# Sixteen experts in column-half pairs with unsplit f32 weights

**Trace summary.** How to read it: one execution, slowest core, us unless ns; L and a number is a source line. 1 busy time by engine, 2 the same in 40 slices (tenths; PEclk the granted TensorE clock), 3 DMA queues, 4 the chain that set the end, 5 groups by cost and what they waited for, 6 DMA issues and landing times.

```text
span 1545.5 us, 21597 instructions
## 1 busy us (share of the span) xinstructions
PE 1520.3 (98%) x8734; PEld 1333.3 (86%) x8734; DVE 1132.8 (73%) x1650; ACT 887.3 (57%) x1355; POOL 44.6 (3%) x83
## 2 busy tenths in 40 slices
PE   8999999999999999999999999899999999999997
PEld 7888899888889888898988888799999888888885
DVE  7567676666757666577686566778887888989997
ACT  6456464455545554457556455455556667777774
POOL 0000000000000000000220000000001100000000
PEclk9999999999999999999999999999999999999999
DMA  9645554564554655453457545355433769999993
GB/s 352 264 169 189 187 191 164 195 241 176 189 207 164 218 190 191 168 174 123 150 191 265 205 177 182 108 194 196 160 137 137 281 238 371 354 345 343 368 365 121
DMA packets 49050, 333.83 MB, mean 216 GB/s; under 512 B 5680, under 2 KB 5936, under 8 KB 10544
## 3 DMA queue, kind: packets, MB, share of 16 engines
q1 hardware_dynamic: 47216, 321.50, 56.7%
q10 hardware_dynamic: 1728, 10.88, 1.8%
HBM read 331.31 MB, written 1.05 MB: 215 GB/s over the span
## 4 chain that ended last, share of the span: by engine, by line
PE 94%; DVE 4%; ACT 1%; POOL 1%; issue 0%; DMA 0%; DVEq 0%; SPq 0%; ACTq 0%
PE psw L515 61%; PE psy L515 31%; PE psw L518 2%; DVE wlo L1782 1%; DVE x L1867 0%; POOL r L2582 0%; DVE xs L1791 0%; DVE x L1880 0%; DMA raw<-in_ws 0%; ACT whi L1214 0%; ACT gb L1323 0%; DVE r L1849 0%; POOL rstd L2540 0%; DVE r L2488 0%; DVE ar L2038 0%
## 5 line engine op out<-in xcount | busy, mean ns | idle before, releaser
L1782 DVE TENSOR_TENSOR wlo<-raw,whi 128x1024 fp32r<-128x1024 f32 (+2 forms) x552 | 635.0, 1198 | 94.5 <-ACT whi L1214 89.9
L515 PE MATMUL psw<-xs,whi 128*128 128x512 f32 (+2 forms) x2400 | 655.3, 347 | 7.0 <-DVE wlo L1782 6.9
L1214 ACT ACTIVATE whi<-raw 128x1024 fp32r<-128x1024 f32 (+2 forms) x552 | 535.4, 1030 | 9.0 <-PE psy L515 6.6
L515 PE MATMUL psw<-xs,wlo 128*128 128x256 f32 x1856 | 492.2, 281 | 0.0
L515 PEld LDWEIGHTS psw<-xs,whi 128*128 128x128 f32 (+1 forms) x2400 | 406.0, 189 | 54.9 <-DVE wlo L1782 6.9
L515 PEld LDWEIGHTS psw<-xs,wlo 128*128 128x128 f32 x1856 | 351.4, 190 | 15.4
L515 PE MATMUL psw<-whi,xs 128*128 128x512 f32 (+1 forms) x736 | 188.9, 365 | 0.6 <-DVE xs L1791 0.6
L515 PE MATMUL psy<-whi,hhi 128*128 128x512 f32 x472 | 158.1, 390 | 0.0
L515 PE MATMUL psy<-whi,hlo 128*128 128x512 f32 x472 | 158.0, 390 | 0.0
L515 PE MATMUL psy<-wlo,hhi 128*128 128x512 f32 x472 | 157.9, 390 | 0.0
L515 PEld LDWEIGHTS psw<-whi,xs 128*128 128x128 f32 x736 | 131.9, 189 | 22.0 <-issue 0.9
(11 more groups left out here) (301 smaller groups left out, 1504.2 us busy)
## 6 DMA issues: line engine op xcount, KB each, us to landing
raw<-in_ws SPq DMA_DIRECT2D x257, 1024.0 KB, 4.9
ar<-in_ws SPq DMA_DIRECT2D x32, 1024.0 KB, 6.8
gb<-in_ln ACTq DMA_DIRECT2D x8, 1024.0 KB, 5.2
raw<-in_ws SPq DMA_DIRECT2D x9, 768.0 KB, 4.3
raw<-in_ws SPq DMA_DIRECT2D x4, 672.0 KB, 4.0
raw<-in_ws SPq DMA_DIRECT2D x8, 256.0 KB, 6.2
ar<-in_memT SPq DMA_DIRECT2D x2, 1024.0 KB, 6.8
ar<-in_xT SPq DMA_DIRECT2D x4, 256.0 KB, 5.1
```

The lines of the kernel that those rows point to most:

```text
L515: return e.matmul(o, l, rr, start=start, stop=stop)
L1214: return e.activation(o, i, ACT.Copy, **k)
L1782: e.tensor_tensor(wlo[i % NS][:, c0:c1], raw_t[slot[i]][:, c0:c1], whi[i % NS][:, c0:c1].bitcast(f32), ALU.subtract).then_inc(*made.up((i, ...
```

**Old kernel.**

| what | value |
|---|---|
| time, median of 3 runs | 1547.81 us |
| span of the profiled execution | 1545.5 us |
| TensorE (PE) busy | 1520.3 us, 98% |
| VectorE (DVE) busy | 1132.8 us, 73% |
| ScalarE (ACT) busy | 887.3 us, 57% |
| moved by DMA over the span | 333.83 MB, mean 216 GB/s |
| chain of waits, by engine | PE 94%, DVE 4%, ACT 1%, POOL 1% |
| largest group on DVE: `wlo` made from `raw` and `whi` | 552 of mean 1198 ns |
| largest group on ACT: `whi` made from `raw` | 552 of mean 1030 ns |

**Computes.**

```python
aff = sigmoid(xt @ w_router)
sel = aff + router_bias
# the best of 4 groups by the sum of its two largest, then the 2 best experts in it
w = aff of the chosen two, divided by their sum
gate, up = split(xb @ w_up[e], 2)
y[e] = (silu(gate) * up) @ w_down[e]          # for the tokens of expert e
out = sum over a token's two experts of w * y  # 256 x 1024
```

**Modification.**

- The 16 experts are taken in nine jobs: one alone, seven pairs, one alone. The two experts of a pair have 64 slots each, and stand on columns 0 to 63 and 64 to 127 of the stationary operand, each with its own streamed weights; their outputs go to the two halves of the partitions of one bank. An expert alone has 128 slots.
- The weights of the experts are used in plain f32 as they land, with no `whi` and `wlo`; so is the gathered activation. There is one f32 matmul where three fp32r ones stood.
- The weights land in 15 slots of 1 MB: three in the scratch area, and the `raw`, `whi` and `wlo` buffers. The first three are loaded just behind the first tile of `w_out_2`, the others as their buffers come free.
- Positions of tokens are counted for each expert and not for each group. The three experts 13, 14 and 15 come first; of the others the fullest is put last, alone. Its place in HBM is read into registers, by which SyncE addresses the loads.
- The result of every job is scattered back by itself. If an expert has more tokens than slots, a flag has up to three more passes run.

The core of the diff:

```diff
+JOBS, PASSES = 9, 4
+FIXED = 3
+WSLOTS = 15
+EROWS = 768
+
+
+def job_columns(n):
+    return (0,) if n == 0 else (15,) if n == JOBS - 1 else (2 * n - 1, 2 * n)
+
+
+def expert_tiles():
+    order = []
+    for n in range(JOBS + 1):
+        for js in ((0, 1), (4, 5), (2, 3)):
+            job = n - 1 if js[0] == 4 else n
+            if 0 <= job < JOBS:
+                order += [(job, q, j) for j in js for q in job_columns(job)]
+    return order
...
+        hold = [nc.alloc_sbuf_tensor_at(f"hold{i}", [128, TILE], f32, offset=ring_at + 4 * TILE * i) for i in range(2 * NS)]
...
+        wslots = [ar[:, 2 * D + TILE * i:2 * D + TILE * (i + 1)] for i in range(3)]
+        wslots += [raw[(main_tiles - 4 + i) % NR][:, :] for i in range(3)]
+        wslots += [hold[(main_tiles - 4) % NS][:, :], hold[NS + (main_tiles - 4) % NS][:, :]]
+        wslots += [raw[(main_tiles - 1) % NR][:, :]]
+        wslots += [hold[h * NS + (main_tiles - 3 + i) % NS][:, :] for i in range(3) for h in range(2)]
+        wslot_after = [None] * 3 + [("raw", main_tiles - 4 + i) for i in range(3)] + [("tile", main_tiles - 4)] * 2
+        wslot_after += [("raw", main_tiles - 1)] + [("tile", main_tiles - 3 + i) for i in range(3) for h in range(2)]
+        assert len(wslots) == len(wslot_after) == WSLOTS
...
-                def up(ex):
-                    bg, bu = bank("egate", v, ex), bank("eup", v, ex)
-                    c0 = 128 * (ex // 4 % 2)
-                    for j in range(4):
-                        if ex == 1 and j == 2:
-                            turn_h(0)
-                        w = Tile("exp_w_up_2", made=s.wlo_made)
-                        for k in range(w.kb):
-                            kk = w.k0 + k
-                            w.wait(k)
-                            for z in range(2):
-                                need.wait_ge(*s.act.at("gx", ex // 8, 2 * (kk // 4) + 1, z))
-                            lh, ll = xhi[:, kk, c0:c0 + 128], xlo[:, kk, c0:c0 + 128]
-                            for b, c in ((bg, 0), (bu, 512)):
-                                mm(b[:, :], lh, w.hi[:, k, c:c + 512], kk == 0, False)
-                            for b, c in ((bg, 0), (bu, 512)):
-                                mm(b[:, :], lh, w.lo[:, k, c:c + 512], False, False)
-                            for b, c in ((bg, 0), (bu, 512)):
-                                ins = mm(b[:, :], ll, w.hi[:, k, c:c + 512], False, kk == 7)
-                        ins.then_inc(*s.pe.up(w.used(), *([("up", ex)] if j == 3 else [])))
-
-                def turn_h(ex):
-                    hs = flat3(hf[:, ex % 2, :, :])
-                    b = bank("hT", v, ex)
-                    need.wait_ge(*s.dve.at("h", ex))
+                    w_ = min(256, 128 * (JOBS - 2 * G))
+                    for q in range(4):
+                        b = bank("gather", v, G, q)
+                        for k in range(2):
+                            c = 128 * (2 * q + k)
+                            for z, src in enumerate((tok_hi, tok_lo)):
+                                for t in range(2):
+                                    ins = mm(b[:, 256 * k:256 * k + w_], src[:, t, c:c + 128], gsel[:, t, 0:w_], z == 0 and t == 0,
+                                             z == 1 and t == 1)
+                        ins.then_inc(*s.pe.up(("bank", ("gather", v, G, q))))
+                    b = bank("weights", v, G)
+                    need.wait_ge(*dve.at("columns"))
+                    for n in range(2 * G, min(2 * G + 2, JOBS)):
+                        c = 128 * (n % 2)
+                        for p0, p1, q in halves(n):
+                            for t in range(2):
+                                ins = mm(b[p0:p1, n % 2:n % 2 + 1], gsel[:, t, c + p0:c + p1].bitcast(f32), wgtq[:, t, q:q + 1], t == 0, t == 1)
+                    ins.then_inc(*s.pe.up(("bank", ("weights", v, G)), ("picked", v, G)))
+
+                def up(n, j):
+                    if j == 0:
+                        claim(4 + 2 * (n % 2), "egate", v, n)
+                        claim(5 + 2 * (n % 2), "eup", v, n)
+                    out = [place["egate", v, n], place["eup", v, n]]
+                    c0 = 128 * (n % 2)
+                    ws = [(p0, p1, weights_in(n, q, j)) for p0, p1, q in halves(n)]
+                    need.wait_ge(*s.act.at("gx", v, n // 2, j))
+                    for k in (2 * j, 2 * j + 1):
+                        for z in range(2):
+                            for p0, p1, w in ws:
+                                ins = mm(out[z][p0:p1, :], xe[:, n // 2 % 2, k, c0 + p0:c0 + p1], w[:, k % 2, 512 * z:512 * z + 512], k == 0, k == 7)
+                    ins.then_inc(*s.pe.up(("used", v, n, j), *([("up", v, n)] if j == 3 else [])))
...
+                def turn_h(n):
+                    b = bank("hT", v, n)
+                    need.wait_ge(*s.dve.at("h", v, n))
                     for k in range(4):
-                        ins = tr(b[:, 128 * k:128 * k + 128], hs[:, 128 * k:128 * k + 128], 128)
-                    ins.then_inc(*s.pe.up(("bank", ("hT", v, ex))))
-
-                def down(ex, n):
-                    c, key = ex // 4, ("ey", v, ex // 4, n)
-                    y = claim(4 + 2 * (c % 2) + n, *key) if ex % 4 == 0 else place[key]
-                    w = Tile("exp_w_down_2", 512 * n, made=s.wlo_made)
-                    hT_hi, hT_lo = hT_of(ex)
-                    need.wait_ge(*s.dve.at("hT", ex))
-                    for k in range(4):
-                        w.wait(k)
-                        mm(y[:, :], hT_hi[:, k, :], w.hi[:, k, :], ex % 4 == 0 and k == 0, False)
-                        mm(y[:, :], hT_hi[:, k, :], w.lo[:, k, :], False, False)
-                        ins = mm(y[:, :], hT_lo[:, k, :], w.hi[:, k, :], False, ex % 4 == 3 and k == 3)
-                    ins.then_inc(*s.pe.up(("edown", ex, n), w.used()))
-
-                def scatter(c, n):
-                    yh, yl = y_of(c, n)
-                    need.wait_ge(*s.dve.at("T", c))
-                    need.wait_ge(*s.dve.at("ysplit", c, n))
+                        ins = tr(b[:, 128 * k:128 * k + 128], hrow[:, n % 2, 128 * k:128 * k + 128], 128)
+                    ins.then_inc(*s.pe.up(("bank", ("hT", v, n))))
+
+                def columns(n):
...
+                def down(n):
+                    y = [bank("ey", v, n, i) for i in range(2)]
+                    need.wait_ge(*s.act.at("hT", v, n))
+                    for j in (4, 5):
+                        ws = [(p0, p1, weights_in(n, q, j)) for p0, p1, q in halves(n)]
+                        for i in range(2):
+                            for k in (2 * j - 8, 2 * j - 7):
+                                for p0, p1, w in ws:
+                                    ins = mm(y[i][p0:p1, :], hTb[:, n % 2, k, p0:p1], w[:, k % 2, 512 * i:512 * i + 512], k == 0, k == 3)
+                            done = ([("bank", ("ey", v, n, i))] if j == 5 else []) + ([("used", v, n, j)] if i else [])
+                            if done:
+                                ins.then_inc(*s.pe.up(*done))
...
+                gather(0)
+                for n in range(JOBS + 1):
+                    if n < JOBS:
+                        up(n, 0)
+                    if n:
+                        turn_h(n - 1)
+                    if n % 2 and n + 1 < JOBS:
+                        gather((n + 1) // 2)
+                    if n < JOBS:
+                        up(n, 1)
+                    if n:
+                        columns(n - 1)
+                        down(n - 1)
+                    if n < JOBS:
+                        up(n, 2)
+                    if n:
+                        for i in range(2):
+                            scatter(n - 1, i)
+                    if n < JOBS:
+                        up(n, 3)
...
+                key, rest_ = largest[:, 0, :], largest[:, 1, :]
+                then(e.scalar_tensor_tensor(out=key, in0=b[:, 32:45], scalar=16.0, in1=desc[:, 0, 0:13], op0=ALU.mult, op1=ALU.add), took(("places",)))
+                then(e.tensor_reduce(small[:, 6:7], key, X, ALU.max))
+                e.tensor_scalar(rest_, key, small[:, 6:7], None, ALU.is_lt)
+                then(e.tensor_scalar(key, key, small[:, 6:7], None, ALU.is_equal))
+                is_, not_ = [largest[:, i:i + 1, :].to_broadcast([128, 6, 13]) for i in range(2)]
+                e.tensor_tensor(by_column[:, :, 3:15], by_expert[:, :, 0:12], not_[:, :, 0:12], ALU.mult)
+                then(e.tensor_tensor(moved, by_expert[:, :, 0:13], is_, ALU.mult))
+                e.tensor_reduce(by_column[:, :, 15:16], moved, X, ALU.add)
+                then(e.tensor_tensor(last, by_expert[:, :, 12:13].to_broadcast([128, 6, 12]), is_[:, :, 0:12], ALU.mult))
+                then(e.tensor_tensor(by_column[:, :, 3:15], by_column[:, :, 3:15], last, ALU.add), ("columns",))
+                e.tensor_copy(first_row, by_column[:, 5, :]).then_inc(*dve.up(("rows",)))
...
```

(191 more changed lines are left out.)

358 lines of the change are left out of this document (155 added, 203 removed).

**Effect.** Run time went down by 2.8%.

The changed kernel takes 1503.49 us, the median of four runs (1499.93 to 1504.23), against 1547.09 us (1546.08 to 1547.83) for the kernel before: a ratio of 0.9715, with a 95% interval of 0.9702 to 0.9729. That is 43.6 us less.

A forecast was written before the change was run, and what follows sets the result against it. It took the expert stage as bound by PE and DMA before, by DMA after: loads until 1490 us, the same 27.5 us tail to 1517.5, plus 2.3 us above the span, about 1520 us, range 1504 to 1540 us.

The forecast's parts named there:

- Both at once as the bound of the kernel before: Expert stage before the change: PE busy without a gap while the DMA engines stand at 0.95 busy and 359 GB/s.
- The pair at 0.85 us, and a job at 26 us: Expert stage: two overlapping 512-column f32 matmuls cost about 0.85 us; a job with gather, turn and scatter 26 us.
- The stage becomes bound by its loads at 370 GB/s: Expert stage after the change: a pair's 12.6 MB take 34 us at 370 GB/s, against 26 us of PE.
- 84 tiles, 88 MB, take 238 us, until 1490: Expert stage: with about 12 tiles landed at 1252 us, loading the other 84 takes 238 us, until 1490.
- nine jobs at 26 us, 235 us of TensorE: Expert stage: PE's work after the change, nine jobs at an estimated 26 us each, 235 us.
- The earlier start of the stream as the gain: Weight loads ahead of the expert stage: an earlier start is what is gained, with about 12 tiles landed at 1252 us.
- Taking the splitting off ScalarE and VectorE gains nothing by itself: Expert stage: the splitting by ScalarE and VectorE leaves it, but was off the path.
- A lower clock behind idle gaps, in the last jobs: Last jobs of the expert stage: idle gaps can cost PE clock, 5 to 15 us more.
- The rival that the pairs would not overlap, at 1650 us: Expert stage: no overlap at 512 columns, 380 us of jobs, about 1650 us in all; slower had chance 0.09.

**Why the prediction missed.**

**The main cause of the gain is that the matmuls of two experts run at the same time on the two halves of TensorE's columns.** An f32 matmul of 512 columns costs 0.86 us at full width, and 0.86 us for two of them on the halves. A pair of experts so takes 26.4 us of TensorE, where two experts by three fp32r matmuls took 35.7 us. These times hold the gathers, turns and scatters. Seven pairs gain 65 us; the two experts that stand alone take the rest of the stage, some 27 us each and not 17.9, and give 19 back. The stage became 46.1 us shorter and the kernel 43.6 us. With both experts of a pair put on the same half in the up steps alone, the kernel took 1600.56 us, 97 more than the changed kernel and 53 more than the one before. With the halves kept but the four matmuls of the first expert issued ahead of the four of the second in each up step, it took 1539.29. Plain f32 without the overlap would have been a loss.

**Both at once as the bound of the kernel before: wrong in one half.** The prediction read 359 GB/s at a DMA share of 0.95 as loads at their limit, beside a full TensorE. Only TensorE was the bound: from 1250 us to the end it waited for other engines for 0.5 us in all, and never for a load. The queue that issues the loads waited 96 times, 269.5 us in total, for VectorE to free a buffer, and the mean of the loads was the demand of the matmuls, 352 GB/s; in slices of 5 us they reached 421 GB/s already.

**The pair at 0.85 us, and a job at 26 us: right.** The overlap was read from eight short f32 records of the attention (1.08 us instead of 1.89). Measured: 3.43 us for four pairs of 512 columns, 0.86 us each, and 26.4 us for a pair's job. The Trainium skill, "TensorE: Matmul & The Clock Gate", Part 3 (Packing small matmuls), says that small matmuls placed on different tiles of the array can run at the same time; the traces agree, with 3.43 us on the two halves against 6.86 us on one, a factor of 2.0.

**The stage becomes bound by its loads at 370 GB/s: this step failed.** It is the term "84 tiles, 88 MB, take 238 us, until 1490", from which the forecast was counted to the end. The loads were not held to 370: where they had free slots they ran at 421 GB/s, and the last had landed by about 1472 us. But neither end decides the time, for TensorE had no idle time from the loads at all. With half of the bytes of the expert weights the kernel took 1503.37 us, the same time. The right sum was the other one in the same text: nine jobs at 26 us, 235 us of TensorE; the stage took 239.45. With the stage's start at 1252 us, those 235 us, the 13.1 us that followed the stage before, and 2.3 us from span to time, it gives 1502 us, where 1503.49 was measured. The Trainium skill, "HBM Reference", Specifications (TRN2), puts a core that streams alone at about 425 GB/s and its share with both cores streaming at about 358; this case shows 421 with a single core at work, and no run here has two.

**The earlier start of the stream as the gain: right as a need, wrong as the cause.** With no expert weight loaded before the stage, the kernel took 1522.67 us, 19.2 more, and TensorE waited 16.2 us for loads; with 6 slots and not 15 it took 1527.38, with 18.4 us of such waits. So the head start and the deep ring keep the loads off the path. They are a condition of the gain, for a pair asks for 12.6 MB in 26.4 us, 477 GB/s, more than the 421 that the loads give; the tiles stored ahead fill the difference. Bytes or slots do not set the time beyond that.

**Taking the splitting off ScalarE and VectorE gains nothing by itself: right, but it is a condition of the gain.** TensorE did not wait for the split weights before, as the 0.5 us above say. With copies and subtractions added until these engines were busy for 65% and 71% of the middle of the stage, the kernel took 1500.26 us, and the loads still ran at 421 GB/s. But in the stage of the kernel before VectorE was busy for 256.42 of 285.57 us, 217.9 us of it with making `wlo`; with the 52.62 us that it has in the changed stage, the splitting would ask for some 270 us of it (an estimate), more than the 239.45 that the stage now takes. No run kept the splitting beside the column halves.

**A lower clock behind idle gaps, in the last jobs: not there, but ahead of the stage.** The prediction allowed 5 to 15 us more for the last jobs. The clock was granted in full in every stretch from 1250 to 1490 us, also behind the one wait of 1.56 us at 1479 us. Just ahead of the stage TensorE waited 1.56 us for VectorE, and behind this the clock was 0.58 from 1234 to 1238 us and 0.56 from 1238 to 1242: the next 24 matmuls of 512 columns took 8.19 us. In the execution with work added on ScalarE and VectorE the clock stayed at 1.00 behind the same wait, the same 24 took 5.54 us, and the stage began 3.3 us earlier. So it was for want of clock that the stage began 3.1 us later than before in the profiled execution of the changed kernel, and single executions can differ by this much. The range should have held the case in which TensorE stays the bound.

**The rival that the pairs would not overlap, at 1650 us, did not happen**, but the run with both experts on one half shows that its price was right: 1600.56 us with only the up steps run one after the other. The down steps hold half as many matmuls and would add some 48 us at the same rate, which makes 1649 (an estimate).

What stays open: whether a load gets slower beside engines that read the very tiles that land, as the added work read constants; and why the same wait of 1.56 us cost clock in one execution and not in another.

**What to carry to other kernels.**

Take a ceiling from the best short slices of a trace, not from the mean of a stretch in which the transfers wait for buffers: compare the mean with what the busy engine asks for first, and if they agree it is a demand. Where two small products have different moving operands, put their stationary operands on the two column halves and issue them in turn: here it paid for f32 at a quarter of the rate in place of three fp32r matmuls. When a stage asks for more than the loads give, storage filled ahead of it can carry the difference, and a run without it measures what it is worth.

**What was not expected of the hardware.**

- Behind the same wait of 1.56 us TensorE's clock fell to 0.56 in one execution and stayed at 1.00 in another, 3.3 us apart at the start of the stage.
- Matmuls on the other column half do not wait until all earlier ones have begun. With four matmuls (eight records) of the first half ahead of four of the second, the second's began with the fifth record of the first's, and the step took 5.2 to 5.4 us (two in a row 8.90); a strict order of starts would have given at least 15 records of 0.43 us, 6.4 us. The order in turn gave 3.43 us.
- The time that a load takes to land says little about the rate. At 421 GB/s the median landing was 18 to 20 us in the changed kernel, 26 to 27 us without the head start, and at 407 GB/s about 9 us with six slots. Rate times landing time gives the tiles in flight, about 8, 11 and 3.5 (an estimate): it is these that the landing time follows.
- A DMA share of 0.95 and 359 GB/s, or 0.99 and 369, does not show a full pipe: both are from the kernel before, whose loads waited for buffers, and the same engines moved 421 GB/s at 1.01 in the changed one. With half of the bytes the share was 0.72 at 237 GB/s.
